# w_down laid out on the host in contiguous 1 MB blocks, one 8 KB row for every partition

### What does this kernel compute?

```python
# D_MODEL = D_EXPERT = 1024, 256 tokens, 32 experts, top 4
def moe_ffn(h, w_router, b_router, w_gate_up, b_gate_up, w_down, b_down):
    ...
    def expert_block(args):
        toks, wts, e = args
        xb = hf[toks]
        gu = xb @ w_gate_up[e] + b_gate_up[e]
        gate, up = gu[:, :D_EXPERT], gu[:, D_EXPERT:]
        gate = jnp.minimum(gate, SWIGLU_LIMIT)
        up = jnp.clip(up, -SWIGLU_LIMIT, SWIGLU_LIMIT)
        glu = gate * jax.nn.sigmoid(SWIGLU_ALPHA * gate)
        y = ((up + 1.0) * glu) @ w_down[e] + b_down[e]
        return y * wts[:, None].astype(y.dtype)
    ...
```

### Which lines change?

Before the launch the host turns w_down from (expert, 1024 rows, 1024) into (expert, 4 blocks, 128 partitions, 2 rows of 1024 words). A transfer of w_down then reads one contiguous block of 1 MB, 8 KB for every partition. Bytes, number of transfers, order, slots, waits and the place of each word in SBUF stay.

```diff
@@ build
         dn_slot = [at("ring", 2048 * (KD + c), 2048).rearrange("p (q n) -> p q n", q=2) for c in range(4)]
+        dn_row = [at("ring", 2048 * (KD + c), 2048) for c in range(4)]
         last_down = [g.rearrange("p (q n) -> p q n", q=2) for g in gu_slot[:4]]
@@ SyncE, first items
             def down(c, item):
-                sp.dma_start(dn_slot[c], w_dn[0, item, c * 256:(c + 1) * 256, :].rearrange("(q p) n -> p q n", p=P))\
-                    .then_inc(s_dn[c], 16)
+                sp.dma_start(dn_row[c], w_dn[item, c]).then_inc(s_dn[c], 16)
@@ SyncE, stream_down
                     sp.wait_ge(S["dn_used"], pair * 8 + (used + c + 1))
-                    sp.dma_start(dn_slot[c], w_dn[0, bass.ds(expert, 1), c * 256:(c + 1) * 256, :]
-                                 .rearrange("o (q p) n -> p (o q) n", p=P)).then_inc(s_dn[c], 16)
+                    sp.dma_start(dn_row[c], w_dn[bass.ds(expert, 1), c].rearrange("o p n -> p (o n)"))\
+                        .then_inc(s_dn[c], 16)
@@ SyncE, last pair
                 sp.wait_ge(S["gu_used"], q * 16 + (16 + c + 1))
-                sp.dma_start(last_down[c], w_dn[0, bass.ds(e_b, 1), c * 256:(c + 1) * 256, :]
-                             .rearrange("o (q p) n -> p (o q) n", p=P)).then_inc(s_gu[c], 16)
+                sp.dma_start(gu_slot[c], w_dn[bass.ds(e_b, 1), c].rearrange("o p n -> p (o n)")).then_inc(s_gu[c], 16)
@@ kernel
-        v = np.ascontiguousarray(value)
+        v = np.asarray(value)
+        if name == "w_down":
+            v = v[0].reshape(E, 4, 2, P, D).transpose(0, 1, 3, 2, 4).reshape(E, 4, P, 2 * D)
+        v = np.ascontiguousarray(v)
```

### Where does the old version spend its time?

The page is one execution under the profiler, slowest core; times in us unless marked ns, Lnnn a source line. Parts: engine busy times, 40 slices in busy tenths (PEclk is TensorE's granted clock), DMA queues, the critical chain, the costliest instruction groups (busy, mean ns, idle before and its releaser), DMA issues.

```text
span 1279.8 us, 14568 instructions
## 1 busy us (share of the span) xinstructions
PE 1154.4 (90%) x5357; PEld 528.9 (41%) x5357; DVE 406.3 (32%) x905; ACT 154.1 (12%) x277; POOL 19.3 (2%) x24
## 2 busy tenths in 40 slices
PE   3999999995999999999999898989899999999994
PEld 0587688853333433323232333333232323232332
DVE  3467246537413312121313132131312121213133
ACT  1111123401000100000000000101000000000003
POOL 1000000002000000000000000000000000000000
PEclk9999999996999999999999999999999999999998
DMA  9987931174999899999999999999999999999991
GB/s 355 370 340 301 396 133 66 66 272 192 372 419 417 358 421 414 422 414 422 414 420 416 418 418 417 419 418 418 416 419 415 421 414 422 415 420 416 418 413 45
DMA packets 92211, 465.17 MB, mean 363 GB/s; under 512 B 8458, under 2 KB 9084, under 8 KB 56316
## 3 DMA queue, kind: packets, MB, share of 16 engines
q1 hardware_dynamic: 89000, 460.99, 88.9%
q10 hardware_dynamic: 2788, 2.82, 0.8%
q0 software_dynamic: 400, 1.05, 0.3%
HBM read 463.79 MB, written 1.05 MB: 363 GB/s over the span
## 4 chain that ended last, share of the span: by engine, by line
PE 42%; SPq 26%; DMA 22%; DVE 5%; issue 4%; ACT 1%; ACTq 0%; DVEq 0%
DMA arena<-in_w_down 21%; SPq L404 13%; PE ps L837 12%; SPq L410 11%; PE ps L601 8%; PE ps L855 6%; PE ps L724 2%; PE ps L747 2%; PE ps L817 2%; PE ps L825 2%; PE ps L696 2%; SPq L414 1%; PE ps L862 1%; PE ps L595 1%; PE ps L564 1%
## 5 line engine op out<-in xcount | busy, mean ns | idle before, releaser
L837 PE MATMUL ps<-arena 128*64 128x512 f32 x2048 | 448.7, 593 | 6.0 <-DMA arena<-in_w_gate_up 6.0
L837 PEld LDWEIGHTS ps<-arena 128*64 128x64 f32 x2048 | 146.1, 137 | 303.1 <-issue 278.8
L855 PE MATMUL ps<-arena 128*64 128x512 f32 x1024 | 234.1, 598 | 28.6 <-DMA arena<-in_w_down 28.0
L1464 DVE TENSOR_SCALAR arena<-ps 128x512 f32<-128x512 f32 x32 | 22.1, 691 | 484.8 <-PE ps L837 484.8
L855 PEld LDWEIGHTS ps<-arena 128*64 128x64 f32 x1024 | 69.0, 136 | 190.4 <-issue 139.7
L601 PE MATMUL ps<-arena 128*128 128x256 f32 x448 | 97.7, 379 | 0.0
L601 PEld LDWEIGHTS ps<-arena 128*128 128x128 f32 x448 | 84.9, 190 | 13.9 <-issue 2.6
L1090 ACT ACTIVATE arena<-arena 128x512 f32<-128x512 f32 x32 | 20.2, 630 | 569.8 <-DVE arena L1464 569.8
L1502 DVE COPY arena<-ps 128x512 f32<-128x512 f32 x34 | 23.5, 691 | 202.7 <-PE ps L817 202.7
L817 PE MATMUL ps<-arena 128*128 128x128 f32 x544 | 66.9, 283 | 22.5 <-ACT arena L1094 22.5
L817 PEld LDWEIGHTS ps<-arena 128*128 128x128 f32 x544 | 63.8, 196 | 26.6 <-issue 25.0
(11 more groups left out here) (245 smaller groups left out, 633.0 us busy)
## 6 DMA issues: line engine op xcount, KB each, us to landing
arena<-in_w_gate_up SPq DMA_DIRECT2D x256, 1024.0 KB, 20.0
arena<-in_w_down SPq DMA_DIRECT2D x128, 1024.0 KB, 15.6
arena<-in_w_ada SPq DMA_DIRECT2D x12, 2048.0 KB, 17.1
arena<-in_w_in SPq DMA_DIRECT2D x10, 2048.0 KB, 16.4
arena<-in_w_mix_out SPq DMA_DIRECT2D x2, 2048.0 KB, 9.2
arena<-in_w_hy_out SPq DMA_DIRECT2D x1, 2048.0 KB, 14.9
arena<-in_w_attn_out SPq DMA_DIRECT2D x1, 2048.0 KB, 19.8
arena<-in_x ACTq DMA_DIRECT2D x1, 1024.0 KB, 11.2
```

The costliest lines, as they stand in the source:

```text
L837: last = mm(ps[64 * h:64 * h + 64, 4 + b, :], hTp[:, k, s * 64:(s + 1) * 64], w[:, b * 1024 + h * 512:b * 1024 + (h + 1) * 512], start=Fal ...
L855: last = mm(ps[64 * h:64 * h + 64, 6, :], lhs, slots[c][:, qq, h * 512:(h + 1) * 512], start=(q == 0), stop=(q == 7))
```

### What were the times without the change?

| what | value |
|---|---|
| time before, median of 3 runs | 1282.21 us (1281.26 to 1282.87) |
| profiled execution, span | 1279.8 us |
| TensorE matmul busy | 1154.4 us, 90% |
| VectorE, ScalarE busy | 406.3 us, 154.1 us |
| moved by DMA | 465.17 MB, mean 363 GB/s |
| packets, and those under 8 KB | 92211, 56316 |
| w_down transfers | 128 of 1024 KB, median 15.6 us from issue to landing |
| w_gate_up transfers | 256 of 1024 KB, median 20.0 us from issue to landing |

### What happened to the run time?

Run time went down by 0.61%.

The kernel after takes 1274.73 us (median of 5 runs, 1274.41 to 1278.26), the kernel before 1282.87 us (median of 5 runs, 1281.26 to 1285.83). The ratio is 0.9939 with a 95% interval from 0.9924 to 0.9955: faster by 0.6%, or 7.8 us with an interval from 5.8 to 9.7 us. The forecast was 1277.0 us.

The account below looks back on a forecast made before the run. The prediction took the weight stream to bound the expert stage until 1162.87 us; 12 pairs at 0.43 us each save 5.2 us from about 1282 us, the tail moving up whole, giving 1277.0 us, range 1273.5 to 1281.0.

Parts of the forecast that it names:

- The stream binds in the expert stage, TensorE does not: Expert stage: weight stream sets the pace at 418 GB/s, 60.2 us a pair, against 55.6 us of TensorE work.
- A w_down transfer takes the form of a w_gate_up transfer and so its rate: w_down transfers: 128 rows of 8 KB for 256 of 4 KB, rate from 412 and 413 to 421 and 422 GB/s.
- The binding holds for about 12 pairs, and behind it the tail moves up whole: Expert stage: stream binds for 11 to 12 pairs, until 1162.87 us; TensorE's own work then sets the end, shifted earlier whole.
- A w_down transfer is worth 0.054 us, so 12 pairs of eight give 5.2 us: w_down, per megabyte: 2.542 to 2.488 us, 0.43 us in a pair of eight transfers, 5.2 us over 12 pairs.
- The way to no gain: the lower rate follows the place written or the traffic beside it: w_down landing: row length not the cause, time stays at 1282 us; chance of within 0.2% was 0.16.
- Fewer descriptors may let SyncE run further ahead, worth nothing, since slots hold it and not issuing: SyncE's issuing of transfers: may run further ahead, but slots hold it, so no gain was counted.

### Why was the prediction right, and which term was too small?

**The main cause.** The kernel got faster, 1274.73 us after 1282.87 us, because w_down goes in rows of 8 KB and no longer in rows of 4 KB, in the part of the expert stage in which the weight stream sets the pace: where w_down lands the rate rose from 410 to over 420 GB/s. With w_down cut into neighbouring pieces of 4 KB again the kernel took 1283.64 us, the time of before (ratio 1.0001, 0.9988 to 1.0014); with rows of 8 KB that lie 32 KB apart it took 1275.50 us, the time of after. So the length of the row is the cause, and neither the contiguous block nor the nearness of a partition's bytes adds anything that these runs can see.

**What a row costs.** The trace has a record for each packet. Mean durations between some 450 and 1140 us of the span:

| row | ns for one packet | ns for 8 KB |
|---|---|---|
| 8 KB (after) | 313.7 | 313.7 |
| 4 KB (before) | 163.5 | 327.0 |
| 2 KB (w_down cut into pieces of 2 KB, 1298.44 us) | 88.5 | 354.0 |

The three lie on one line: some 13 ns for a row and 37.5 ns for a KB (1024 bytes). The 2 KB row came out as the other two had foretold (88 ns). The rate falls by less than the packets lengthen, since packets overlap, which shows in a DMA share above 1: it is 1.01 in the stretches of 8 KB rows, 1.03 in those of 4 KB and 1.05 to 1.06 in those of 2 KB, at 421, 410 and 388 GB/s. From 8 KB to 4 KB a transfer's packets lengthen by 0.106 us on an engine (16 x 163.5 - 8 x 313.7 ns), while the part of the expert stage in which the stream binds was longer by 0.076 us for each of its 95 w_down transfers (715.25 us before, 708.06 us after).

The direction agrees with the Trainium skill, page "DMA: Bandwidth & Descriptors", section "Why small descriptors are slow (HBM only)", which puts a fixed overhead of about 3 cycles on each packet, with beats of 32 bytes. An estimate from that overhead alone: 4 KB is 128 + 3 cycles, 8 KB is 256 + 3, so a byte costs 1.2% more in rows of 4 KB. Here the packets lengthened by 4.2% for a byte and the rate fell by 2.6% (421 to 410), so the measurement decides: the fixed price of a row is larger in this case than that estimate.

**Step by step.**

- *The stream binds in the expert stage, TensorE does not.* Right: DMA busy share above 1.00 at 418 GB/s before, 422 GB/s after, TensorE busy 92.3 and 93.5 of 100 us.
- *A w_down transfer takes the form of a w_gate_up transfer and so its rate.* Right: 421 and 424 GB/s in the stretches where w_down lands after the change, 421 beside it.
- *The binding holds for about 12 pairs, and behind it the tail moves up whole.* Right: 7.19 us were saved between 447.7 us and the last binding transfer, and the tail took 116.8 us after and 116.9 us before. A pair went from 60.2 us (25.17 MB at 418 GB/s) to 59.6 us (at 422), still above TensorE's 55.6 us.
- *A w_down transfer is worth 0.054 us, so 12 pairs of eight give 5.2 us.* This is the term that was too small. It took 412 and 413 GB/s for w_down from stretches of 10 us in the kernel before. Their edges held w_gate_up: 13% and 8% of the bytes in them came in rows of 8 KB. Eight us from inside each of three such stretches, again of the kernel before, show the lower rate:

```profile
731.50:739.50 8.00, 6.13 (x28) 1.61 (x26) 6.15 (x14) 0.63 (x1) 0.00 (x0) 1.00 1.03 410
747.00:755.00 8.00, 8.00 (x40) 2.73 (x38) 0.00 (x0) 0.00 (x0) 0.00 (x0) 1.00 1.03 411
791.50:799.50 8.00, 6.13 (x28) 1.67 (x26) 5.92 (x13) 0.63 (x1) 0.00 (x0) 1.00 1.03 410
```

At 410 GB/s a megabyte takes 2.558 us and at 421.5 GB/s 2.488 us, a difference of 0.070 us. With that the sum is 12 x 8 x 0.070 = 6.7 us in place of 5.2 us. The profiled stretch was 7.19 us shorter, 0.076 us for a transfer, and the ratio of the runs gives 7.8 us (5.8 to 9.7). Where the half us between 6.7 and 7.19 comes from is not shown.

- *The way to no gain: the lower rate follows the place written or the traffic beside it.* It does not. In the same slots w_down now lands at 421 and 424 GB/s. And with w_down left in rows of 8 KB and w_gate_up cut into pieces of 4 KB the kernel took 1289.53 us, and w_gate_up landed at 410 GB/s in its own slots.
- *Fewer descriptors may let SyncE run further ahead, worth nothing, since slots hold it and not issuing.* The reason was half right. SyncE did run further ahead. Its waits for a free slot of w_gate_up between 450 and 1280 us (total, times, longest), after:

```profile
SPq L404 <- PE ps L836: 211.9, 30, 17.3
```

and before:

```profile
SPq L404 <- PE ps L837: 132.1, 30, 10.8
```

It waited 80 us longer for the same slots, and it lost less time in issuing: the durations of its w_down issues between 450 and 1140 us add up to 195.5 us before and to 122.8 us after, those of w_gate_up to 200.4 and 196.4 us. So before the change issuing took 396 of these 690 us, more than waiting for slots of both tensors (191 us). No run took SyncE's issuing apart from the number of rows, so that it was worth nothing is argued and not shown. What speaks against its having paid is that the engines were full already (DMA share above 1.00 before), and that within one kernel the rate differs by the rows in flight: with w_down in pieces of 2 KB it lands at 387 to 389 GB/s, and w_gate_up from the same queue at 422.

### What carries over to other kernels?

Where a stream of large transfers sets the pace, look for the transfers with shorter rows and compare the rate while they land with the rate while longer rows land: the gain of a longer row is that difference in us for a megabyte, times the transfers that land while the stream binds. A host layout that makes a partition's bytes one row is then worth it, and a contiguous block beyond that gained nothing here. Read a rate from the inside of a stretch, well off its edges: edges with a tenth of another kind of transfer hid a fifth of the difference here (412.5 GB/s in place of 410, against 421.5).

### What did the runs show of the hardware that was not expected?

A row's length still counts at 4 KB: 410 GB/s against 421 at 8 KB and 388 at 2 KB, all with 16 engines busy throughout (DMA share above 1.00).

The time that SyncE spends on an issue of w_down changed too (min, median, max ns), before and after:

```profile
L410 SPq DMA_DIRECT2D arena<-in_w_down x120: 367/384/4627, 355.0 to 1221.0; - x120
```

```profile
L410 SPq DMA_DIRECT2D arena<-in_w_down x120: 327/333/2595, 355.1 to 1213.9; - x120
```

And with w_down cut into neighbouring pieces of 4 KB, then of 2 KB:

```profile
L411 SPq DMA_DIRECT2D arena<-in_w_down x120: 539/554/4424, 358.9 to 1225.4; - x120
```

```profile
L411 SPq DMA_DIRECT2D arena<-in_w_down x120: 541/2396/8786, 357.9 to 1244.3; - x120
```

The shortest issue does not follow the number of rows: 256 rows took 367 ns before and 539 ns as neighbouring pieces, and 512 rows 541 ns. The longest issue of w_down does, with 2.60 us for 128 rows, 4.63 and 4.42 us for 256 and 8.79 us for 512; but an issue of w_gate_up, 128 rows too, took up to 3.37 us before. Why an issue takes so long, no run here shows.
